# Prompt attention bias added by TensorE, wider reads of the gated delta state, gate sums one group later

### Which function is being tuned?

```python
# differential attention, one block of 128 queries, per head; bias is a function of q_pos - k_pos
s1 = einsum('bqhd,bshd->bhqs', qblk[..., :dh], k1) * scale + bias
s2 = einsum('bqhd,bshd->bhqs', qblk[..., dh:], k2) * scale + bias
p1, p2 = softmax(where(visible, s1, -inf)), softmax(where(visible, s2, -inf))
out = einsum('bhqs,bshe->bqhe', p1 - lam * p2, vf)

# gated delta rule, one chunk
u = wv_c - einsum('bhlk,bhkv->bhlv', wk_c, S)
o = einsum('bhlk,bhkv->bhlv', qg_c, S) + einsum('bhij,bhjv->bhiv', aqk_c, u)
S = gl_c * S + einsum('bhlk,bhlv->bhkv', kd_c, u)
# with the gates: gc = cumsum(g), g = -exp(a_log) * softplus(a_raw + dt_bias)
```

### Which lines change?

The bias of the prompt's scores is put into PSUM by TensorE, as a product of the unit matrix with the table of biases, ahead of each score product, which then accumulates onto it; VectorE's addition goes. A read of a sample state moves as many of the following columns as there are, up to 32 of each of the two sources (64 in all) in place of 4 of each; the columns that belong to later sequences are overwritten by the later reads. The gate sums are issued after group 6 of the projection in place of group 5, and VectorE takes them up one group later.

```diff
 # TensorE, prompt attention
+                after(hankel_in, 16)
                 def scores(n):
                     hd, qt = jobs[n]
-                    nk = 128 * (qt + 1)
+                    nk, back = 128 * (qt + 1), 128 - 128 * qt
+                    for sub in range(2):
+                        nc.tensor.matmul(bank[2 * (n % 2) + sub][:, 0:nk], ident, hankel[:, hd, back:back + nk], start=True, stop=False)
                     for sub in range(2):
                         r = slice(64 * sub, 64 * sub + 64)
                         last = nc.tensor.matmul(bank[2 * (n % 2) + sub][:, 0:nk], W(Q_)[r, hd, 128 * qt:128 * qt + 128], W(1)[r, hd, 0:nk],
-                                                start=True, stop=True)
+                                                start=False, stop=True)
 # TensorE, gated delta projection
-                    if c == 5:
+                    if c == 6:
                         gate_sums()
 # TensorE, reads of the sample states
-                out = bank[a][:, 0:256].rearrange("p (w q b t) -> p w q b t", w=2, q=4, b=DEC_B)
+                out = bank[a][:, 0:256].rearrange("p (w n) -> p w n", w=2)
+                rows = work[:, 0:2].rearrange("p w c n -> p w (c n)")
                 for b_ in range(DEC_B):
-                    c0 = SEQ + DEC_T * b_
-                    last = nc.tensor.matmul(out[:, :, q, b_, :], S0[a][:, q, b_, :], work[:, 0:2, hd, c0:c0 + DEC_T], start=True, stop=True)
+                    at, c0 = NS * q + DEC_T * b_, NT * hd + SEQ + DEC_T * b_
+                    n = min(NS, 4 * NS - at)
+                    last = nc.tensor.matmul(out[:, :, at:at + n], S0[a][:, q, b_, :], rows[:, :, c0:c0 + n], start=True, stop=True)
 # VectorE, prompt attention
                 def maxima(n):
-                    c, hd, back = 2 * (n % 2), jobs[n][0], 128 - 128 * jobs[n][1]
-                    both_ = banks[:, c:c + 2, 0:nk]
-                    link(TT(both_, both_, hankel[:, hd:hd + 1, back:back + nk].broadcast_to([128, 2, nk]), ALU.add))
-                    V.tensor_reduce(neg_max[:, c:c + 2], both_, axis=AX.X, op=ALU.max, negate=True).then_inc(max_ready, 1)
+                    c = 2 * (n % 2)
+                    V.tensor_reduce(neg_max[:, c:c + 2], banks[:, c:c + 2, 0:nk], axis=AX.X, op=ALU.max, negate=True).then_inc(max_ready, 1)
...
-                after(hankel_in, 16)
 # VectorE, gated delta projection
-                    if c == 6:
+                    if c == 7:
                         after(gsum_raw)
```

### What does the profiler show before the change?

How to read it: one execution, slowest core, us unless ns; L and a number is a source line. 1 busy time by engine, 2 the same in 40 slices (tenths; PEclk the granted TensorE clock), 3 DMA queues, 4 the chain that set the end, 5 groups by cost and what they waited for, 6 DMA issues and landing times.

```text
span 2916.1 us, 63553 instructions
## 1 busy us (share of the span) xinstructions
PE 2829.3 (97%) x28189; PEld 2621.3 (90%) x28189; DVE 1698.6 (58%) x2572; ACT 1176.2 (40%) x1835; POOL 255.5 (9%) x334
## 2 busy tenths in 40 slices
PE   7999999999999998999999999999999999999998
PEld 7997778899999985999999888889999978788997
DVE  5646465765565556765564674456556465656654
ACT  4434333544444334544443563234444343335442
POOL 1001011100000201000000110410000010111001
PEclk9999999999999997999999999899999999999999
DMA  7443400654653754444544433254464443206531
GB/s 246 151 141 129 154 10 5 190 160 138 193 164 124 254 186 156 145 155 146 185 144 134 156 125 93 57 164 154 139 202 154 137 146 131 26 4 178 167 125 56
DMA packets 349205, 402.68 MB, mean 138 GB/s; under 512 B 31210, under 2 KB 303999, under 8 KB 348573
## 3 DMA queue, kind: packets, MB, share of 16 engines
q1 hardware_dynamic: 337696, 360.58, 38.6%
q0 software_dynamic: 11312, 39.25, 4.4%
HBM read 385.22 MB, written 14.57 MB: 137 GB/s over the span
## 4 chain that ended last, share of the span: by engine, by line
PE 89%; DVE 7%; ACT 2%; issue 1%; DMA 1%; POOL 0%; SPq 0%; DVEq 0%; ACTq 0%; POOLq 0%
PE banks L909 23%; PE banks L911 22%; PE banks L910 22%; PE banks L942 2%; PE banks L1075 2%; PE banks L1318 2%; PE banks L1290 1%; PE banks L1023 1%; PE banks L1782 1%; DVE h L2541 1%; PE banks L1916 1%; PE banks L899 1%; DVE work L2724 1%; PE banks L1487 1%; PE banks L1399 0%
## 5 line engine op out<-in xcount | busy, mean ns | idle before, releaser
L2556 DVE TENSOR_TENSOR w_lo<-ring,w_hi 128x2048 fp32r<-128x2048 f32 (+1 forms) x304 | 611.4, 2012 | 412.3 <-ACT w_hi L2087 412.2
L909 PE MATMUL banks<-h_hi,w_hi 128*128 128x288 f32 x2816 | 839.1, 298 | 7.3 <-DVE h_lo L2548 6.7
L910 PE MATMUL banks<-h_hi,w_lo 128*128 128x288 f32 x2816 | 833.2, 296 | 0.0
L911 PE MATMUL banks<-h_lo,w_hi 128*128 128x288 f32 x2816 | 830.3, 295 | 0.0
L2087 ACT CAST w_hi<-ring 128x2048 fp32r<-128x2048 f32 (+1 forms) x304 | 511.5, 1683 | 586.1 <-PE banks L911 555.6
L909 PEld LDWEIGHTS banks<-h_hi,w_hi 128*128 128x128 f32 x2816 | 529.2, 188 | 10.5 <-issue 6.0
L911 PEld LDWEIGHTS banks<-h_lo,w_hi 128*128 128x128 f32 x2816 | 532.2, 189 | 0.0
L910 PEld LDWEIGHTS banks<-h_hi,w_lo 128*128 128x128 f32 x2816 | 530.1, 188 | 0.4
L909 PE MATMUL banks<-hid_hi,w_hi 128*128 128x288 f32 x1408 | 416.6, 296 | 0.0
L910 PE MATMUL banks<-hid_hi,w_lo 128*128 128x288 f32 x1408 | 416.0, 295 | 0.0
L911 PE MATMUL banks<-hid_lo,w_hi 128*128 128x288 f32 x1408 | 415.0, 295 | 0.0
(11 more groups left out here) (582 smaller groups left out, 4161.5 us busy)
## 6 DMA issues: line engine op xcount, KB each, us to landing
ring<-in_ffn_w_gate SPq DMA_DIRECT2D x88, 1024.0 KB, 5.5
ring<-in_ffn_w_up SPq DMA_DIRECT2D x88, 1024.0 KB, 8.0
ring<-in_ffn_w_down SPq DMA_DIRECT2D x64, 768.0 KB, 4.6
ring<-in_ffn_w_down SPq DMA_DIRECT2D x64, 640.0 KB, 5.9
ring<-in_rwkv_w_rkv SPq DMA_DIRECT2D x24, 1024.0 KB, 6.6
ring<-in_gdn_w_in SPq DMA_DIRECT2D x16, 1024.0 KB, 6.4
ring<-in_attn_w_qkv SPq DMA_DIRECT2D x12, 1024.0 KB, 7.3
ring<-in_rwkv_w_o SPq DMA_DIRECT2D x8, 1024.0 KB, 6.2
```

What stands on the lines that cost most here:

```text
L909: nc.tensor.matmul(out, w_hi_k, x_hi_k, start=start, stop=False)
L910: nc.tensor.matmul(out, w_lo_k, x_hi_k, start=False, stop=False)
L911: return nc.tensor.matmul(out, w_hi_k, x_lo_k, start=False, stop=stop)
L2556: nc.vector.tensor_tensor(w_lo[e][:, 0:k, :], raw, w_hi[e][:, 0:k, :], ALU.subtract).then_inc(w_lo_ready, 1)
```

### What were the times without the change?

| | |
|---|---|
| time, median of 3 runs | 2914.7 us (2911.57 to 2921.17) |
| profiled execution, time | 2917.8 us |
| its span | 2916.1 us, mean granted TensorE clock 0.987 |
| TensorE busy | 2829.3 us, 97% of the span |
| VectorE busy | 1698.6 us, 58% |
| ScalarE busy | 1176.2 us, 40% |
| chain that ended last | TensorE 89%, VectorE 7%, ScalarE 2%, issue 1%, DMA 1% |

### What happened to the run time?

Change in run time: -0.16%.

The changed kernel took 2913.46 us in the median of 12 runs, beside 2918.85 us for the kernel before in the same sessions: a ratio of 0.9984, with a 95% interval of 0.9976 to 0.9991. One execution of the changed kernel, at 3013.88 us and a mean clock of 0.889, was a disturbed one and is left out of the ratio. The profiled execution took 2912.37 us, its span was 2910.7 us (2916.1 before), and its mean granted clock 0.994 (0.987 before).

What follows compares the result with a forecast made beforehand. TensorE was taken to set the pace almost everywhere, though thinly used at half clock where the change acts. Attention -4, state reads -2 and gate sums +2 us summed to -4 us, 2911 us, range 2900 to 2922.

Steps and rivals of the forecast that it cites:

- The total: Whole kernel: -4 us to 2911 us, with chances of 0.27 faster, 0.6 within 0.3%, 0.13 slower.
- The reads: Sample state reads: 56 more columns cost +3 or +6 us, a held clock gives back some 9; taken as -2 us.
- the pace at half clock: State reads: weight loading sets the pace, 0.11 us per pass at full clock and 0.18 at half.
- The attention: Prompt's attention: about 8 us of VectorE addition removed, unit products added, clock partly up; -4 us, between -8 and +4.
- the products cost roughly what the scores cost: Prompt's attention: added unit products cost 8 times (1.0 + 0.5) = 12 us at half clock, 6 at full.
- The gate sums: Projection: moved behind group 6, they leave its wait for VectorE and add their own 1.5 to 2.6 us: +2 us.

### Why the total was right and two of its terms were not

**What decided the outcome.** The time fell by 0.16% (ratio 0.9984, 0.9976 to 0.9991) because the wider reads of the sample states keep TensorE at its full clock. With these wide reads alone the kernel measured the same ratio, 0.9984 (0.9975 to 0.9994); with the bias products alone it measured 1.0005 (0.9995 to 1.0014). In all three traces with reads of up to 64 columns (the whole change, the reads alone, the change with the gate sums put back) the stretch from the first read to the solve took 26.5 to 26.6 us at a granted clock of 1.00. In the four traces with 8 columns (the kernel before and three kernels with changes in the attention only) it took 35.5, 35.7, 28.7 and 32.3 us, at 0.70, 0.69, 0.91 and 0.77. Their mean is about 33, so the reads gained about 6.5 us on average, and 2 to 9 us by the trace that one happens to hold.

**The total.** The prediction was 2911 us, with 0.6 for a time within 0.3% of before; 2913.46 us came of it, 5.4 us below the median of before where -4 us had been forecast. That the sum came so near is in part luck: the reads gave more than their -2 us, and the attention, forecast at -4, gave less, with no gain in the time when it was changed alone. The two errors had opposite signs.

**The reads: right mechanism, wrong size.** The prediction put the wider reads at -2 us: +3 us for the 56 added columns at full clock (+6 at half), against some 9 us given back if the clock held, and it weighed the two. The cost side of the term was wrong. The columns cost next to nothing: sixteen passes (a read of one state shows as two) took 1.69 us with 8 columns and 1.73 us with up to 64, both at full clock and at the same place in the order of work, and 32 passes took 3.67 us in both. And the clock held fully, at 1.00, where the prediction had left it open.

The prediction also misread the pace at half clock. It took 8.49 us for 48 passes as half clock, 0.18 us each, but these 48 passes began at full clock. Windows of the kernel before, the reads alone (window, its length, busy time and passes of PE and PEld, granted clock, DMA share, GB/s):

```profile
1869.80:1871.70 1.90, 1.90 (x18) 1.90 (x18) 1.00 0.00 0
1872.00:1878.20 6.20, 6.20 (x30) 6.20 (x30) 0.50 0.28 85
```

That is 0.11 us per pass at full clock and 0.21 at half, a factor of two: a held clock saves 0.10 us per pass and not 0.07. Each pass loads its own 128-column weight tile. As 8 and 64 columns go at the same pace, the columns don't set it; that the weight load does is inferred. The Trainium skill ("TensorE: Matmul & The Clock Gate", LDWEIGHTS (loading the stationary operand)) puts a weight load at its columns divided by 1.2, in ns, an estimate of 107 ns for 128 columns. The trace agrees at full clock (0.11 us per pass); at half clock it shows twice that (0.21 us), and there the measurement decides.

**The attention: the exchange came out near zero.** The prediction had VectorE's addition of the bias worth about 8 us (its own sum gives 8.9), its replacement by products 6 us at full clock or 12 at half, a clock that comes up in part, and -4 us in sum. Without addition or products the attention took 39.2 us; with the addition (three traces) 49.7, 49.6 and 48.9; with the products in its place (three traces) 47.7, 46.6 and 45.8. So the addition, with the lower clock that went with it, had cost about 10 us (49.4 in the mean less 39.2, which is one trace) and the products cost about 7.5 of them (46.7 less 39.2): 2.7 us are left, inside the range given (-8 to +4) and smaller than the 4. The step that the products cost roughly what the scores cost did not hold: for a job with 256 keys at full clock the chain has 0.87 us of bias products beside 0.66 us of score products, where about 0.5 had been forecast. The clock did come up, from 0.72 to 0.79 with the addition to between 0.94 and 1.00. It was not the products alone that raised it: with neither addition nor products it was 0.87, and with both, 0.86 and 54.4 us. Taking the addition away brought the clock up as well.

Of the 2.7 us nothing shows in the time of the bias products alone. Its trace lost 1.4 us in the unchanged work behind the attention (501.3 us from the sample's output transposes to the gate sums, 499.9 before), and the loss lies at the start of the gated DeltaNet, where the granted clock was lower. Windows of the same work, the kernel before and the one with the bias products alone (all engines, as in the result section):

```profile
1624.50:1646.50 22.00, 21.60 (x290) 18.73 (x289) 16.99 (x40) 10.34 (x23) 1.55 (x4) 0.84 0.34 111
...
1618.80:1642.20 23.40, 23.16 (x289) 20.33 (x288) 16.95 (x40) 10.44 (x23) 1.56 (x4) 0.78 0.31 105
```

Why the clock was lower there is open. With the wide reads in place too, the kernel with the bias products had a median of 2907.28 us beside 2908.84 without them, 1.6 us apart and within the scatter of the runs.

**The gate sums: as forecast.** The prediction said that group 6 of the projection would still wait for VectorE's low weights, and that the sums, which had filled that wait, would come on top: +2 us, between 1.5 and 2.6. In the changed kernel group 6 waited 5.14 us, the sums then took TensorE from 1669.29 to 1671.09 us, and the stretch from the end of group 5 to the first product behind group 8 grew from 16.8 to 18.75 us. With the sums put back it was 16.9 us, and the kernel took 2907.28 us, a ratio of 0.9980 (0.9970 to 0.9989) to before. That interval holds the 0.9984 of the whole change, so the cost of the move is read from the traces.

**What stays open.** By the means of the traces, the terms sum to -6.5 - 2.7 + 1.9 = -7.3 us; the medians differ by 5.4 us, and the interval of the ratio allows 2.6 to 7.0 us. Part of the rest may be work that the change does not touch: in eight traces with the same code up to the attention, the last transposes ahead of it began between 1105.9 and 1113.2 us, and the changed kernel's trace has the latest of them. Its 3.4 us beside the trace before are there by the output projection of the first layer (536.4 against 533.0 us), some 580 us ahead of the first changed instruction, and no run shows that the change does that.

### What carries over to other kernels?

Where many small products each load their own weights, look at the granted clock of that stretch first: widening what they move, with columns that are overwritten anyway, was close to free here and took the stretch from about 33 us in the mean to 26.5. An addition moved from VectorE to TensorE is an exchange: price both sides (10 us against 7.5 here), at the clock that the stretch will have afterwards. Before work is moved out of a wait, ask what ends that wait: if it is another engine, the wait stays, and the work comes on top.

### What did the runs show of the hardware?

A busy TensorE is not yet a TensorE at full clock: in the reads of the kernel before it was busy in 35.50 of 35.50 us by the profile, and the granted clock was 0.70 in the mean. Nor is that clock a fixed property of the kernel. The reads with 8 columns were the same instructions in four traces, and took 28.7 to 35.7 us; in the trace of the kernel before, the clock had fallen to half in the reads by 1849.6 us, while in the one with 28.7 us every run of passes but the last was at the full rate (7.29 us for the last 48 passes, 8.49 before). The Trainium skill says of the slow products at the start of a kernel that their number varies from run to run of one kernel ("TensorE: Matmul & The Clock Gate", What's actually happening); these four traces (28.7 to 35.7 us) show the like in the middle of one. One trace of such a stretch is a sample: the pair of traces gave 8.9 us, the traces together 6.5, and the time of the reads alone fell by 3.9 us in the median.
